# Score products ahead of the turn in a differential attention, and expert dots behind the next weight split

**Profile.** The page is one execution under the profiler, slowest core; times in us unless marked ns, Lnnn a source line. Parts: engine busy times, 40 slices in busy tenths (PEclk is TensorE's granted clock), DMA queues, the critical chain, the costliest instruction groups (busy, mean ns, idle before and its releaser), DMA issues.

```text
span 2567.8 us, 37245 instructions
## 1 busy us (share of the span) xinstructions
PE 2218.9 (86%) x13474; PEld 1816.6 (71%) x13474; DVE 1571.0 (61%) x2847; ACT 957.4 (37%) x1715; POOL 753.5 (29%) x732
## 2 busy tenths in 40 slices
PE   7998997999999898889996999895787687877778
PEld 7998976999899794689986999792683233332223
DVE  4545537554865664586457664666676676676664
ACT  4444354444444333444444553442432122121211
POOL 0000017000810360081000000000047777776774
PEclk9999978999899896889997999995798888999999
DMA  5555515555565470255542466440279999999998
GB/s 180 171 169 166 196 63 171 192 171 173 162 206 168 135 232 32 91 169 190 168 128 86 153 189 183 160 153 4 66 274 402 409 409 409 409 410 409 409 409 318
DMA packets 154296, 551.74 MB, mean 215 GB/s; under 512 B 17345, under 2 KB 19905, under 8 KB 153153
## 3 DMA queue, kind: packets, MB, share of 16 engines
q1 hardware_dynamic: 70512, 244.87, 30.0%
q0 software_dynamic: 80640, 293.64, 29.4%
q10 hardware_dynamic: 3024, 11.69, 1.3%
HBM read 549.08 MB, written 1.05 MB: 214 GB/s over the span
## 4 chain that ended last, share of the span: by engine, by line
PE 67%; DVE 13%; DMA 13%; POOL 3%; issue 3%; ACT 2%; ACTq 0%; DVEq 0%
PE psum L429 18%; PE psum L431 17%; PE psum L430 17%; PE psum L1871 8%; DMA space<-in_peer_u,idxs 4%; DMA dab<-in_peer_u,idxs 3%; DMA freed<-in_peer_v,idxs 2%; PE psum L489 2%; DMA raw<-in_peer_v,idxs 2%; DVE xl L1369 1%; DVE psum L1358 1%; POOL freed L2482 1%; DMA vt<-in_peer_v,idxs 1%; DVE sq L2163 1%; DVE wl L387 1%
## 5 line engine op out<-in xcount | busy, mean ns | idle before, releaser
L387 DVE TENSOR_TENSOR wl<-raw,wh 128x1024 fp32r<-128x1024 f32 (+1 forms) x475 | 609.1, 1287 | 578.9 <-ACT wh L381 577.2
L429 PE MATMUL psum<-xh,wh 128*128 128x272 f32 (+1 forms) x2760 | 816.9, 296 | 80.5 <-DVE xl L1369 72.8
L431 PE MATMUL psum<-xh,wl 128*128 128x272 f32 (+1 forms) x2760 | 807.9, 293 | 0.0
L430 PE MATMUL psum<-xl,wh 128*128 128x272 f32 (+1 forms) x2760 | 806.7, 292 | 0.0
L381 ACT ACTIVATE wh<-raw 128x1024 fp32r<-128x1024 f32 (+1 forms) x475 | 491.0, 1037 | 509.6 <-PE psum L431 497.0
L429 PEld LDWEIGHTS psum<-xh,wh 128*128 128x128 f32 x2760 | 537.1, 195 | 92.8 <-issue 69.3
L430 PEld LDWEIGHTS psum<-xl,wh 128*128 128x128 f32 x2760 | 538.1, 195 | 0.0
L431 PEld LDWEIGHTS psum<-xh,wl 128*128 128x128 f32 x2760 | 537.9, 195 | 0.0
L2467 POOL DMA_INDIRECT space<-in_peer_u,idxs x144 | 138.2, 959 | 764.0 <-DVE idxs L2257 722.3
L1871 PE MATMUL psum<-freed,space 128*128 128x512 f32 x564 | 273.4, 632 | 83.7 <-ACT space L1706 59.1
L1871 PEld LDWEIGHTS psum<-freed,space 128*128 128x128 f32 x564 | 109.0, 201 | 245.6 <-issue 182.5
(11 more groups left out here) (310 smaller groups left out, 2393.7 us busy)
## 6 DMA issues: line engine op xcount, KB each, us to landing
raw<-in_gu SPq DMA_DIRECT2D x176, 512.0 KB, 4.1
raw<-in_dn SPq DMA_DIRECT2D x96, 512.0 KB, 4.2
space<-in_ada POOLq DMA_DIRECT2D x48, 512.0 KB, 4.6
raw<-in_up SPq DMA_DIRECT2D x32, 512.0 KB, 3.9
raw<-in_in SPq DMA_DIRECT2D x30, 512.0 KB, 3.8
raw<-in_dn SPq DMA_DIRECT2D x32, 384.0 KB, 3.2
raw<-in_na_qkv SPq DMA_DIRECT2D x24, 512.0 KB, 3.9
raw<-in_da_qkv SPq DMA_DIRECT2D x24, 512.0 KB, 4.4
```

Of the source, the lines that this page charges most:

```text
L387: v.tensor_tensor(wl[:, n % SLOTS, 0:width], raw[:, n % SLOTS, 0:width], wh[:, n % SLOTS, 0:width].bitcast(F32), ALU.subtract).then_inc(sp ...
L429: pe.matmul(dst, wh[:, s, w_], xh_, start=first, stop=False)
L430: pe.matmul(dst, wh[:, s, w_], xl_, start=False, stop=False)
L431: mm = pe.matmul(dst, wl[:, s, w_], xh_, start=False, stop=last)
```

**Old kernel.**

| What | Value |
|---|---|
| time, median of 3 runs | 2574.09 us (2566.05 to 2574.15) |
| the profiled execution | 2569.71 us, span 2567.8 us |
| busy over the span: TensorE, VectorE, ScalarE, GpSimd | 2218.9, 1571.0, 957.4, 753.5 us |
| attention items, 987 to 992 us: TensorE busy, granted clock | 4.32 of 5 us, 0.50 |
| wq3, 1880 to 1900 us: TensorE busy, VectorE busy, DMA share | 15.27 of 20 us, 13.93 of 20 us, 1.01 |
| 1900 to 1920 us: VectorE busy, DMA share | 19.66 of 20 us, 0.86 |
| gather, 2000 to 2540 us: DMA share, rate | 1.03, 409 GB/s |
| first dot of head 1 | 1925.52 us |

**Task.**

```
def diff_attention(...):                       # 8 heads, two score maps each
    q, k, v = split(h @ w_qkv, 3)
    logits = einsum('bhsqd,bhskd->bhsqk', q_blk, k) + bias
    p = softmax(logits)
    a = p[:, :, 0] - lam * p[:, :, 1]
    o = einsum('bhqk,bhkd->bhqd', a, v)
    return (rmsnorm(o, subln_g) * (1.0 - lambda_init)) @ w_o

def peer_ffn(h, wq, keys, u_tab, v_tab):
    q = (ht @ wq).reshape(t, 8, 2, 128)
    sa, sb = q[:, :, 0] . keys[0], q[:, :, 1] . keys[1]
    va, ia = top_k(sa, 16);  vb, ib = top_k(sb, 16)
    top, pos = top_k(va + vb, 16)              # 16 of 256 pairs
    g = softmax(top)
    a = gelu(einsum('thkd,td->thk', u_tab[eidx], ht))
    return einsum('thk,thkd->td', g * a, v_tab[eidx])
```

**Change tried.** In the differential attention TensorE issues the score products of item n+2 before the turn of item n; until now they stood behind it. Beside wq3 VectorE makes the second split of block 2 before any dot of head 0 (three dots stood ahead of it), and the dots are spread so that no more than two stand between two splits, with four behind the last split of block 5. The number of instructions and their operands stay as they were.

```diff
@@ pe_da
         for n in range(DA_N):
+            if n + 2 < DA_N:
+                scores(n + 2)
             turned(n)
             if n in DA_RESTS:
                 rest_turned(n)
-            if n + 2 < DA_N:
-                scores(n + 2)
             if n:
                 items_end(n - 1)
@@ beside_wq3, after_wq3
             if b == 1:
                 top(0)
-            elif b == 2:
+            elif 3 <= b <= 5:
+                dot(0, 4 * b - 10)
+                dot(0, 4 * b - 9)
+
+        def after_wq3(b, i, nb):
+
+            if b == 2:
                 v.wait_ge(tok_turned, 1)
-                for k in range(3):
-                    dot(0, k)
-            elif b == 3:
-                dot(0, 5)
-                dot(0, 6)
-            elif b == 4:
-                dot(0, 9)
-                dot(0, 10)
-            elif b == 5:
-                dot(0, 13)
+            if 2 <= b <= 5:
+                dot(0, 4 * b - 8)
+                dot(0, 4 * b - 7)
+            if b == 5:
                 dot(0, 14)
-
-        def after_wq3(b, i, nb):
-
-            if b in (2, 3, 4):
-                dot(0, 4 * b - 5)
-                dot(0, 4 * b - 4)
-            elif b == 5:
                 dot(0, 15)
                 top(1)
         walk(v, L["wq3"], dve_split, beside_wq3, after_wq3)
```

**Forecast.** The prediction took the attention to be bound by a chain through TensorE and VectorE taking turns, with no transfer beside it. Waits 9.6, clock 3 and split 1.2 us sum to 14 us, giving 2560 us, between 2549 and 2569.

**Outcome.** Run time went down by 1.4%.

| | before | after |
|---|---|---|
| time, median | 2570.07 us (2559.69 to 2574.15) | 2532.07 us (2527.04 to 2536.68) |
| profiled execution, span | 2567.8 us | 2534.8 us |
| attention: last product of qkv to the table load of the square root | 967.71 to 1048.00 us, 80.3 us | 964.24 to 1014.33 us, 50.1 us |
| from there to the end | 1519.8 us | 1520.5 us |
| indices of head 0 to indices of head 1 | 44.5 us | 44.8 us |

The ratio is 0.9858, with a 95% interval of 0.9816 to 0.9899: 26 to 47 us less. In the two profiled executions the spans differ by 33.0 us: 3.5 us were already there when the attention began, where nothing was changed; 30.2 us lie in the attention; behind it the new kernel lost 0.7 us.

A forecast was written before the change was run, and what follows sets the result against it.

The forecast's parts named there:

- TensorE and VectorE take turns, and score products brought forward fill the gap: Differential attention: TensorE idles 14.5 us in 13 waits for VectorE's mixing; score products of item n+2 go into that gap.
- Waits of 9.6 us go, nothing else changes with the order: Differential attention: of 14.5 us waits, the longest (3.6) and about 1.3 at the end stay; 9.6 us go, unreplaced at equal clock.
- The clock gives 3 us: Differential attention: TensorE without pauses reaches its high clock earlier, an item taking about 2.0 us instead of 2.93; counted 3 us.
- At wq3 TensorE's wait is not on the path, and a split in VectorE's idle time gives 1.2 us: Beside wq3: TensorE's 4.7 us wait goes without moving the end; one split moved into VectorE's idle time starts the gather 1.2 us earlier.
- The strongest way to the other side, a gather that starts late while the clock stays at 1.2 GHz: Wq3 and attention: head 0's rows come free later, the late gather loses more than attention gives; 2582 us, slower given 0.04.

**Why the prediction was right in direction and wrong in size.**

The change was forecast to give 14 us (2560 us, between 2549 and 2569) and took the median from 2570.07 to 2532.07 us, ratio 0.9858 (0.9816 to 0.9899). The main cause is the differential attention: it shrank from 80.3 to 50.1 us. The new order of TensorE's work alone, with the dots as they were, gave nearly the same ratio (0.9863, from 0.9817 to 0.9908) and the same 50.1 us; the new placing of the dots alone gave 1.0007 (0.9985 to 1.0028). The 30.2 us are two effects, a higher granted clock of TensorE and the order itself. With the old order kept, but TensorE's waits filled with products that nobody needs, the granted clock went from 0.62 to 0.97 and the attention took 67.0 us, 13.3 us less; the new order, without these products, took 50.1 us at a clock of 0.93. The added products cost at most 4.8 us where no wait was left for them, so by this estimate 13.3 to 18.1 us belong to the clock and 12.1 to 16.9 us to the order. No run had the new order at 1.2 GHz throughout, so this split holds for the clock first and the order second.

- **TensorE and VectorE take turns, and score products brought forward fill the gap: right.** The waits for the mixing fell from 14.5 to 6.3 us.
- **Waits of 9.6 us go, nothing else changes with the order: too small.** This was worked out mostly at 1.2 GHz, where TensorE's idle time in an item is 0.69 us. Already there an item gains more than its wait: the new order took 2.69 us for the one full item at that clock (970.53 to 973.22 us), where the prediction had 3.0 us, and most regular turns of the old order are 3.73 us apart (3.66 us in the prediction). At 2.4 GHz the values of the older item take 0.7 us instead of 1.2, VectorE and ScalarE take as long as before, and so the wait of the old order is longer: 1.19 us in the few items of the old kernel that ran fast (before the turn at 1030.04 us, for one). An item of the old order needs 2.93 us at that clock, one of the new order about 1.9 us. At about the same high clock the order was worth 12.1 to 16.9 us. The start counted too: the two first waits for a mixing, 3.63 and 1.83 us, became 1.44 us for the logits and 0.83 us; I had left the first untouched.
- **The clock gives 3 us: this is the step that failed most.** The prediction saw that a TensorE without pauses should reach 2.4 GHz earlier, and that an item would then take about 2.0 us, which was right. But it counted only 3 us, about three items' worth. The clock rose within the first items, between 973 and 975 us, and stayed at 1.00 to the last. TensorE's busy time in the attention fell from 65.2 to 41.2 us for the same instructions. Even in the old order the higher clock is worth at least 13.3 us, with 36 added products in it. The values of the two meta items alone gained more than the 3 us: those of the first took 6.22 us at 1.2 GHz (1011.59 to 1017.81 us in the kernel before) and 3.55 us at 2.4 GHz (989.98 to 993.53 after), those of the second, during which the clock of the kernel before rose, 4.55 us (1019.63 to 1024.18) and 3.55 us, so 3.7 us for both. They have no wait to remove, so a count of waits misses them.
- **At wq3 TensorE's wait is not on the path, and a split in VectorE's idle time gives 1.2 us: the first half right, the second wrong.** TensorE's wait fell from 4.7 to 2.2 us and the end didn't move. The time between the indices of head 0 and of head 1 was 44.8 us instead of 44.5, and 45.0 with the dots alone. VectorE saved one split of 1.1 us in it, but the second dot started 12.6 us after the indices instead of 11.0. In both kernels with the new dots one more weight load of 512 KB was issued in that stretch (7 against 6), and a gathered row took a median of 10.1 and 10.2 us to land instead of 8.5 and 8.6. In the first 15 us behind the indices the loads moved 1.57 MB instead of 1.05 MB and the gather 3.0 MB instead of 3.6 MB, at nearly the same rate in all (304 and 310 GB/s). That the one caused the other is the likeliest reading; no run changed the load alone.
- **The strongest way to the other side, a gather that starts late while the clock stays at 1.2 GHz, did not come.** The gather started 0.3 us late, and the clock rose.

The order and the clock belong together. In one execution with the new order in the first six items only, the clock rose as with the full change, fell back to 0.50 between the first two turns in the old order, and stayed there for the meta items; the attention took 73.9 us. These two turns had waits of 1.02 and 1.25 us. In the kernel before, the clock fell from 1.00 to 0.50 at about 1032 us, amid waits of 1.19 us:

```profile
1028.14 0.71 PE L926 MATMUL psum<-vt,sil 128*128 128x128 f32 x4
1030.04 0.44 PE L906 MATMUL psum<-ident,space 128*128 128x128 f32 x2 [1.19 <-DVE space L1078]
```

The new order had single waits as long, 1.33 us before the turn at 985.10 us and 1.22 us before that at 1011.01 us, and kept 1.00, so the length of one wait does not decide it. The Trainium skill says of this, in "TensorE: Matmul & The Clock Gate", section "What's actually happening", that "the default state is throttled, and activity releases the throttle", and in its section "A second HAM failure mode: psum-queue depth-cycling" that short idle times between groups of matmuls make the clock go back and forth. The traces agree with the second: in the kernel before the clock fell to 0.50 at about 974 us, was at 1.00 from about 1022 to 1032 us and fell again, 0.62 on average, against 0.97 with the same order and the waits filled. With the first they agree only in part: with the new order in the first six items only, TensorE was busy for 5.00 of 5 us in four stretches in a row (985 to 1005 us) and the clock stayed at 0.50.

What stays open: in the profiled executions 3.5 of the 33.0 us had come about before the attention, where the kernels are the same, and executions of one kernel differ by about 20 us. The difference of the medians, 38 us, is more than the 30 us that the traces place; the interval, 26 to 47 us, holds both. Why the same meta items ran at 0.50 throughout when only the first six items had the new order, but reached 1.00 at about 1022 us in the kernel before, both with TensorE busy for 5.00 of 5 us, is not settled either.

**What to carry to other kernels.**

Where two engines take turns on small items, look at TensorE's granted clock in that stage before counting waits: if it is at half, removing the waits may also bring the high clock back, and then the products without any wait gain too, as the values of a meta item did here (6.22 to 3.55 us). Price a new order twice, once with the durations of the low clock and once with those of the high one, with the other engines' times kept as they are, and let the range span both. Filling the waits with unneeded products is a quick test of the least that the clock is worth; what they cost where there is no wait to fill comes on top (up to 4.8 us here).

**What the runs showed of the hardware.**

- Unneeded work made the kernel faster: two more products in each of 18 items, and the median fell from 2569.77 to 2553.25 us, ratio 0.9939 (0.9918 to 0.9960).
- Once at 1.00 the clock held with TensorE busy for 3.76 of 5 us in the new order, while in the old order it was at 0.50 with 4.32 of 5 us busy. The busy share of a stretch in the records does not tell the clock by itself.
- A split moved into VectorE's idle time did not shorten it: the gathered rows for which it waited landed 1.6 us later, while one more weight load was under way. The Trainium skill, "DMA: Bandwidth & Descriptors", section "Queues, rings and completion order", says that each DMA engine goes round-robin between the queue rows that have work; landing times of 10.2 us instead of 8.6 us with one more load beside the gather fit that, and no run here shows the arbitration itself.
